# Attention masks of layers one and two: added on VectorE with the row maxima instead of on TensorE

**Trace summary.** One profiled execution on the slowest core, in us unless ns is written; L12 is line 12 of the kernel. 1 busy time (PEld: TensorE's weight loads), 2 busy tenths in 40 slices (PEclk: granted clock), 3 DMA queues, 4 the chain that ended last, 5 costly groups with the idle time before them and its releaser, 6 DMA issues. The chain is left out here.

```text
span 1881.2 us, 35235 instructions
## 1 busy us (share of the span) xinstructions
PE 1832.6 (97%) x13160; PEld 1697.6 (90%) x13160; DVE 1141.9 (61%) x1645; ACT 889.1 (47%) x1336; POOL 148.5 (8%) x180
## 2 busy tenths in 40 slices
PE   6999999999999999999999998999999999999998
PEld 5899998899898778999999788999999999988886
DVE  6555655655665666766556555666666666754445
ACT  6454454445445455454343444555454445433333
POOL 1001101000101100000000000100000000023331
PEclk9999999999999999999999998999999999999999
DMA  7545455565444455655555464665666665666664
GB/s 227 166 140 158 145 156 164 183 182 164 143 137 144 135 179 170 180 180 155 148 155 158 155 193 130 202 191 180 193 197 200 196 194 178 193 204 194 192 192 141
DMA packets 234939, 324.33 MB, mean 172 GB/s; under 512 B 12288, under 2 KB 170260, under 8 KB 234224
## 3 DMA queue, kind: packets, MB, share of 16 engines
q1 hardware_dynamic: 233440, 318.61, 55.3%
q0 software_dynamic: 1136, 4.58, 0.8%
q10 hardware_dynamic: 288, 0.11, 0.0%
HBM read 321.14 MB, written 2.11 MB: 172 GB/s over the span
## 5 line engine op out<-in xcount | busy, mean ns | idle before, releaser
L1701 DVE TENSOR_TENSOR w_low<-raw,w_high 128x1024 fp32r<-128x1024 f32 x603 | 736.7, 1230 | 635.8 <-ACT w_high L1206 634.0
L1206 ACT CAST w_high<-raw 128x1024 fp32r<-128x1024 f32 x603 | 628.1, 1050 | 688.3 <-PE bank L507 360.5
L505 PE MATMUL bank<-hT_high,w_high 128*128 128x256 f32 x2640 | 740.6, 281 | 8.3 <-DVE hT_low L1718 2.8
L507 PE MATMUL bank<-hT_high,w_low 128*128 128x256 f32 x2640 | 733.3, 278 | 0.0
L506 PE MATMUL bank<-hT_low,w_high 128*128 128x256 f32 x2640 | 733.3, 278 | 0.0
L505 PEld LDWEIGHTS bank<-hT_high,w_high 128*128 128x128 f32 x2640 | 498.3, 189 | 13.3 <-issue 3.4
L506 PEld LDWEIGHTS bank<-hT_low,w_high 128*128 128x128 f32 x2640 | 497.7, 189 | 1.3 <-issue 1.2
L507 PEld LDWEIGHTS bank<-hT_high,w_low 128*128 128x128 f32 x2640 | 497.8, 189 | 0.0
L513 PE MATMUL bank<-w_high,yT_high 128*128 128x512 f32 x384 | 152.2, 396 | 3.3 <-POOL yT_low L2496 1.8
L514 PE MATMUL bank<-w_low,yT_high 128*128 128x512 f32 x384 | 150.5, 392 | 0.0
L515 PE MATMUL bank<-w_high,yT_low 128*128 128x512 f32 x384 | 150.4, 392 | 0.0
(11 more groups left out here) (320 smaller groups left out, 2119.5 us busy)
## 6 DMA issues: line engine op xcount, KB each, us to landing
raw<-in_w_up SPq DMA_DIRECT2D x176, 512.0 KB, 4.5
raw<-in_w_in SPq DMA_DIRECT2D x88, 512.0 KB, 3.7
raw<-in_w_down SPq DMA_DIRECT2D x88, 512.0 KB, 4.4
raw<-in_w_swa SPq DMA_DIRECT2D x72, 512.0 KB, 3.7
raw<-in_w_c SPq DMA_DIRECT2D x50, 512.0 KB, 3.8
raw<-in_w_mlao SPq DMA_DIRECT2D x32, 512.0 KB, 3.7
raw<-in_w_swao SPq DMA_DIRECT2D x32, 512.0 KB, 3.7
raw<-in_w_out SPq DMA_DIRECT2D x32, 512.0 KB, 3.6
```

The lines of the kernel that those rows point to most:

```text
L505: nc.tensor.matmul(to, h, act_h[:, chunk, :], start=first, stop=False, skip_group_check=True)
L507: return nc.tensor.matmul(to, l, act_h[:, chunk, :], start=False, stop=last, skip_group_check=True)
L1206: nc.scalar.copy(whi(tile, i, n), raw[s][:, :]).then_inc(high_made, 1)
L1701: v.tensor_tensor(wlo(tile, i, n), raw[s][:, :], whi(tile, i, n).bitcast(F32), ALU.subtract).then_inc(low_made, 1)
```

**Starting point.**

- median of 3 runs: 1879.05 us (1878.17 to 1880.46)
- the profiled execution's own time, its span: 1883.02 us, 1881.2 us
- TensorE busy in the span: 1832.6 us (97%)
- VectorE busy: 1141.9 us (61%)
- ScalarE busy: 889.1 us (47%)
- MLA scores in the trace: from 102.7 to 289.8 us
- SWA scores in the trace: from 454.3 to 669.7 us
- mean granted TensorE clock: 0.994

**Computes.**

```python
# MLA, one block of 128 queries
s = (einsum('bqhd,bkhd->bhqk', qn, k_nope) + einsum('bqhr,bkr->bhqk', qr, k_rope)) * scale
s = jnp.where(key_idx[None, :] <= q_idx[:, None], s, NEG_INF)
p = jax.nn.softmax(s, axis=-1)
out = einsum('bhqk,bkhd->bqhd', p, v)
# SWA: keys of the block before and of its own, window 128, a sink logit per head
s = einsum('bnqhgd,bnkhd->bnhgqk', qb, kw) * (D ** -0.5)
s = jnp.where((diff >= 0) & (diff < 128) & (key_abs >= 0), s, NEG_INF)
m = jnp.maximum(jnp.max(s, axis=-1, keepdims=True), sink)
e = jnp.exp(s - m)
p = e / (jnp.sum(e, axis=-1, keepdims=True) + jnp.exp(sink - m))
o = einsum('bnhgqk,bnkhd->bnqhgd', p, vw)
```

**Change tried.** The two mask matmuls of a pair go. For each pair VectorE first clears one small column (`carry`), then runs four `tensor_tensor_reduce` instructions, one for each head and block of queries: each adds the mask to the scores, writes the sum into `prob` in SBUF and the row maximum into `mx`. ScalarE takes the exponentials in place in `prob`. TensorE may write the next scores as soon as the maxima are taken, and VectorE waits for the transposes of the pair before. The third attention (MoBA) keeps its form.

```diff
-        masks_r = sb("identity_and_masks", [P, 4, P], F32R, a0)
+        masks = sb("masks", [P, 4, P], F32, a0)
...
+        causal_masks = mdiag, masks[:, 0:2, :].rearrange("p b n -> p (b n)")
+        window_masks = mdiag, masks[:, 2:4, :].rearrange("p b n -> p (b n)")
...
-                    after(pe, ml["exp_done"], i - 1)
+                    after(pe, ml["nb_ready"], i - 1)
...
-                            f32mm(to, qr[:, q * P:(q + 1) * P], krz[:, h, 0:nk], False, False)
-                        diagonal = sc[:, h, :].rearrange("p (q b n) -> p q b n", q=2, b=2)[:, :, 0, :]
-                        last = f32mm(diagonal, ident_r, mdiag_twice, False, True)
+                            last = f32mm(to, qr[:, q * P:(q + 1) * P], krz[:, h, 0:nk], False, True)
...
-                        f32mm(sc[:, h, first:first + nk], qs[half, m, q * P:(q + 1) * P], kz[half, i - 1, h, 0:nk],
-                              q == 0, False)
-                for h in range(2):
-                    last = f32mm(sc[:, h, 0:384], ident_r, mask_band, False, True)
+                        last = f32mm(sc[:, h, first:first + nk], qs[half, m, q * P:(q + 1) * P], kz[half, i - 1, h, 0:nk],
+                                     q == 0, True)
...
-                    nc.scalar.activation(prob[:, h, 0:P], sc[:, h, 0:P], ACT.Exp, bias=nb[:, 0, h:h + 1], scale=scale,
+                    nc.scalar.activation(prob[:, h, 0:P], from_[:, h, 0:P], ACT.Exp, bias=nb[:, 0, h:h + 1], scale=scale,
...
+            def masked_maximum(q, h, added):
+
+                cols = slice(0, P) if q == 0 else slice(P, 384)
+                return v.tensor_tensor_reduce(prob[:, h, cols], sc[:, h, cols], added, 1.0, LEAST, ALU.add, ALU.max,
+                                              mx[:, q, h:h + 1])
...
-                v.reduce_max(mx[:, 0, :], sc[:, :, 0:P], axis=AX.X)
-                done(v.reduce_max(mx[:, 1, :], sc[:, :, P:384], axis=AX.X))
+                if added is None:
+                    v.reduce_max(mx[:, 0, :], sc[:, :, 0:P], axis=AX.X)
+                    done(v.reduce_max(mx[:, 1, :], sc[:, :, P:384], axis=AX.X))
+                else:
+                    after(dve, st["pt_ready"], p)
+                    v.memset(carry[:, :], 0.0)
+                    for h in range(2):
+                        for q in range(2):
+                            last = masked_maximum(q, h, added[q])
+                    done(last)
```

More of the change, by code:

```diff
@@ L38 @@
 NEG = -1e30
+LEAST = -3.4e38
 MASK = -2.0 ** 100
@@ L252, in program @@
         sd = sb("sink_distance", [P, 2, 2], F32, att)
+        carry = small[:, 62:63]
         rc = sb("row_rcp", [P, 2, 2], F32, att)
@@ L337, in program @@
         mprev = cst[:, C_MPREV:C_MPREV + P]
-        ident_r = masks_r[:, 0, :]
-        mdiag_twice = masks_r[:, 1:2, :].to_broadcast([P, 2, P])
-        mask_band = masks_r[:, 1:4, :]
+        causal_masks = mdiag, masks[:, 0:2, :].rearrange("p b n -> p (b n)")
+        window_masks = mdiag, masks[:, 2:4, :].rearrange("p b n -> p (b n)")
         pT_row = pT[:, :, :].rearrange("p h n -> p (h n)")
@@ L746, in weighted_values @@
                 last.then_inc(st["o_ready"], 1)
-            pe.wait_ge(masks_made, 1)
             mla_step(0, True, False)
@@ L795, in swa_scores @@
                 after(pe, sw["q_placed"], i)
-                after(pe, sw["exp_done"], p)
+                after(pe, sw["nb_ready"], p)
                 for first, q, nk in ((0, 0, P), (P, 1, SEQ)):
@@ L1271, in chunks_high, with exponentials @@
                     last.then_inc(hh_done, 1)
-            def exponentials(st, p, scale, w=None):
+            def exponentials(st, p, scale, from_):
                 after(act, st["nb_ready"], p + 1)
-                after(act, st["pt_ready"], p)
+                if from_ is sc:
+                    after(act, st["pt_ready"], p)
                 for h in range(2):
-                    nc.scalar.activation(prob[:, h, 0:P], sc[:, h, 0:P], ACT.Exp, bias=nb[:, 0, h:h + 1], scale=scale,
+                    nc.scalar.activation(prob[:, h, 0:P], from_[:, h, 0:P], ACT.Exp, bias=nb[:, 0, h:h + 1], scale=scale,
                                          accum_out=rs[:, 0, h:h + 1])
-                    last = nc.scalar.activation(prob[:, h, P:384], sc[:, h, P:384], ACT.Exp, bias=nb[:, 1, h:h + 1],
+                    last = nc.scalar.activation(prob[:, h, P:384], from_[:, h, P:384], ACT.Exp, bias=nb[:, 1, h:h + 1],
                                                 scale=scale, accum_out=rs[:, 1, h:h + 1])
@@ L1365, in mla_step @@
                 if attend:
-                    exponentials(ml, i - 1, MLA_SCALE)
+                    exponentials(ml, i - 1, MLA_SCALE, prob)
                 if not gated_first:
@@ L1426, in exps @@
                         p = 4 * (i - 1) + m
-                        exponentials(sw, p, SWA_SCALE)
+                        exponentials(sw, p, SWA_SCALE, prob)
                         nc.scalar.activation(es[:, :, :], sd[:, :, :], ACT.Exp).then_inc(sw["sink_exp"], 1)
@@ L1559, in moba_step @@
                 if attend:
-                    exponentials(mb, i - 1, 1.0)
+                    exponentials(mb, i - 1, 1.0, sc)
                 tile(1)
@@ L1740, in roots_in_columns, with row_maxima @@
                 dve.wait_ge(r_done, n)
-            def row_maxima(st, p, scale, sink=None):
+            def masked_maximum(q, h, added):
+                cols = slice(0, P) if q == 0 else slice(P, 384)
+                return v.tensor_tensor_reduce(prob[:, h, cols], sc[:, h, cols], added, 1.0, LEAST, ALU.add, ALU.max,
+                                              mx[:, q, h:h + 1])
+            def row_maxima(st, p, scale, added=None, sink=None):
                 after(dve, st["s_ready"], p + 1)
                 after(dve, st["nb_ready"], p)
-                v.reduce_max(mx[:, 0, :], sc[:, :, 0:P], axis=AX.X)
-                done(v.reduce_max(mx[:, 1, :], sc[:, :, P:384], axis=AX.X))
+                if added is None:
[8 more added lines that the diff above has]
+                    done(last)
                 if sink is None:
@@ L1881, in mla_step @@
                 if attend:
-                    row_maxima(ml, i - 1, MLA_SCALE)
+                    row_maxima(ml, i - 1, MLA_SCALE, causal_masks)
                 if not gated_first:
@@ L1916, in _ @@
             mla_step(0, True, False)
+            dve.wait_ge(masks_made, 1)
             with dve.Fori(1, 8) as i:
@@ L1994, in maxima @@
                               small[:, bass.ds(i * 8 + (2 * m - 8), 2)])
-                        row_maxima(sw, p, SWA_SCALE, s2.unsqueeze(1).to_broadcast([P, 2, 2]))
+                        row_maxima(sw, p, SWA_SCALE, window_masks, s2.unsqueeze(1).to_broadcast([P, 2, 2]))
                 def norm(m):
@@ L2500, in _ @@
             pool.wait_ge(consts_in, 16)
-            g_.tensor_copy(masks_r[:, 0, :], ident)
-            g_.tensor_copy(masks_r[:, 1:3, :], cst[:, C_MDIAG:C_MDIAG + 2 * P])
-            g_.tensor_copy(masks_r[:, 3, :], mdiag).then_inc(masks_made, 1)
+            g_.memset(masks[:, 0, :], 0.0)
+            g_.tensor_copy(masks[:, 1:3, :], cst[:, C_MDIAG:C_MDIAG + 2 * P])
+            g_.tensor_copy(masks[:, 3, :], mdiag).then_inc(masks_made, 1)
             reciprocal_roots(4, 2, RANK, c_ss, 1, c_rstd)
```

**Forecast.** TensorE was taken to set the pace in both attention layers; 8.6 us of removed masks less 3.5 us given back in five waiting pairs made about 5 us, so 1874.0 us, between 1870.0 and 1879.0.

**Outcome.** About level: a run takes 0.21% less time than it did.

The changed kernel took 1875.28 us (median of 14 runs, 1873.81 to 1881.17) against 1879.49 us (median of 14) before: a ratio of 0.9979, 95% interval 0.9972 to 0.9987, so 4 us or 0.2% faster.

The account below looks back on a forecast made before the run.

Parts of the forecast that it names:

- MLA's term: MLA masks on TensorE: 0.12 to 0.15 us each, 16 of them, so removing them gains 1.9 to 2.4 us.
- what a SWA mask holds: SWA masks on TensorE: 0.35 to 0.46 us for each of 16 pairs, so removal gains 5.6 to 7.4 us.
- which pairs have no slack: TensorE waits for divided probabilities in five pairs, 4.1 us in all; for most pairs VectorE's added work lies in gaps.
- what a waiting pair loses: In five waiting pairs added work costs in full and 0.4 us of shorter scores isn't gained: about 3.5 us back.
- exponentials from SBUF: ScalarE's exponentials reading SBUF instead of PSUM: put at no difference.
- The maxima: VectorE's four two-input instructions and small clearing replace two maxima: 0.6 us more by durations, about 0.4 us with overlap.
- the way to slower: Fused instruction at half rate: softmax over 1.5 us longer per pair, about 1887 us; slower by over 0.2% had chance 0.10.

**Why the prediction came out right in size, and which of its steps did not.**

The forecast was 1874.0 us, 5 us faster; measured were 1875.28 us, about 4 us faster (interval 2.4 to 5.3). A step of a loop holds one pair of heads in MLA and four pairs in SWA; the distances below lie between the same transposes of one step and the next. The forecast said that TensorE sets the pace, that taking the masks off it gives 8.6 us, and that 3.5 us come back in five pairs that already wait for the softmax.

**The main cause.** The mask matmuls were cheap, 0.24 us for an MLA pair and 0.35 us for a SWA pair. MLA keeps all of it, since in the changed kernel 2.3 us and more lie between a pair's finished probabilities and their transposes: its loop step went from 26.37 to 26.14 us, 1.9 us for the layer, and with the change in MLA alone it was the same. SWA's loop steps went only from 60.01 to 59.90 us, because the added length of the softmax chain (scores, maxima, exponentials, division) is paid there in nine of twelve pairs. With the masks kept and VectorE's and ScalarE's new work added a step took 60.96 us, 0.95 more. With the masks left out and nothing in their place it took 59.24 us, 0.77 less; a stretch of tile matmuls ran 0.28 us slower in that kernel than in the one before and in the full change, so the masks themselves hold 1.05 us of a step, three pairs' worth, and 1.05 less 0.95 is the 0.1 us that is left. Three pairs of the last SWA step win 0.34 us each, 1.0 us. MLA's 1.9, 0.3 in the SWA loop and 1.0 behind it make 3.2 us of the 4. The remaining 1 us can be noise, as 3.2 lies inside the interval, and no experiment assigns it. Falls of the clock make up little of it: among executions with a mean granted clock of 0.996 the medians are 1879.0 us for the kernel before and 1875.05 for the full change, still 4.0 apart.

**Right: MLA's term.** What the masks hold in MLA was forecast at 1.9 to 2.4 us from their columns; measured were 1.9 us, the lower end.

**Right, at its lower end: what a SWA mask holds.** Forecast at 0.35 to 0.46 us, because part of the distance in the timeline is the drain of the scores. Measured: 0.46 us gone, 0.11 us back at the tile's second matmul, which starts 0.23 us behind the first instead of 0.12; that it bears there what the masks had borne is likely, not shown. 16 times 0.35 are 5.6 us.

**Wrong: which pairs have no slack.** The forecast took five pairs from the list of TensorE's waits and said that the added work of the others lies in gaps. The list counts a wait only beyond the modelled end of the matmul before, which lies 0.28 us behind its start, and leaves out the shortest. In the kernel before, the second pair of a step has its transposes 0.37 us behind the last tile matmul (0.12 us is the pace of a stream) and 0.05 us behind the end of VectorE's last division (538.67 and 0.35 make 539.02), and the timeline names no wait:

```profile
538.67 0.35 DVE L1765 TENSOR_SCALAR prob<-prob,row_rcp 128x256 f32<-128x256 f32 x1
538.70 0.28 PE L507 MATMUL bank<-hT_high,w_low 128*128 128x256 f32 x1
539.07 0.88 PE L543 MATMUL bank<-constants,prob 128*128 128x128 f32 x6
```

In the changed kernel the same pair shows it:

```profile
535.23 0.44 PE L544 MATMUL bank<-constants,prob 128*128 128x128 f32 x2 [0.23 <-DVE prob L1776]
```

So nine loop pairs wait, the first, second and fourth of each of three steps: already in the kernel before, the transposes of each of these nine start 0.05 to 0.06 us behind the last division, those of the third pair 1.5 us behind it and MLA's at least 2.9. The added chain alone cost 0.95 us per step, 2.85 us, where the forecast had 0.4 us in five pairs, 2.0 us.

**Partly wrong: what a waiting pair loses.** The forecast took the 0.4 us of removed masks as lost in every pair that waits. With the masks left out, the second and fourth pair of a step came 0.34 us sooner all the same: their chain starts from a tile that TensorE reaches after the masks, so both move together. Only the first pair of each step loses it, three in the loop and one in the last step: its chain starts from the values of the pair before, ahead of the masks. In the second step its maxima start 6.44 us behind the transposes of the pair before with the masks (510.21 to 516.65) and without them (506.03 to 512.47). There the removed time turns into waiting. In the last step TensorE waits at that place for GpSimd's split of the output rows, 2.0 us instead of 1.4. The forecast's sum has a slip here as well: 0.4 us of added work and 0.4 us of masks not gained are 0.8 us a pair and 4.0 us for five, where it wrote 0.7 and 3.5.

**A cost put at nothing: exponentials from SBUF.** They take 395 and 494 ns instead of 367 and 473, and with their accumulator reads the four of a pair take 0.15 us more (1.87 against 1.72 us from first start to last end). The maxima, forecast at 0.4 us more, took 0.18 us more (the fused instruction of 256 columns 419 ns, where 479 had been assumed). The two together are 0.33 us, close to the 0.4 by luck.

**Not met: the way to slower.** The forecast gave a small chance to a slower kernel, if the fused instruction went at half the rate of VectorE's others. It goes at their rate: 419 ns for 256 columns, against 0.42 us for a plain addition of that size.

**The total: partly luck.** By the distances, 8 times 0.24 and 16 times 0.35 are 7.5 us removed where 8.6 were forecast. Given back were 2.85 us for the longer chain in nine pairs and 4 times 0.35 us in the first pairs of the steps, 4.3 us where 3.5 were forecast: too few waiting pairs and too dear a loss in each nearly cancelled. That leaves 3.2 us against a forecast of 5. The measured 4 us lie nearer to the forecast by the 1 us that nothing here explains.

**What to carry to other kernels.**

Ask of every removed instruction which wait follows it and where that wait's chain starts: it counts in full if the chain starts behind it, and not at all if it starts ahead. Read slack from the end of the producer to the start of the consumer, and from the distances between starts, not from the list of waits: in one pair here it hid 0.25 us. Work moved from the busiest engine to one with 61% load is free only where the result is not awaited; here the same move was free in one layer and cost most of its gain in the loop of the next.

**What the runs showed of the hardware.**

Equal streams of tile matmuls (256 columns, granted clock 1.00) run at one of two paces, about 113.5 or 117.8 ns from start to start, and keep it for a tile or more. Which one a stretch gets came again in a second profile with one exception (near 516 us in the kernel before, where a shorter wait made up for it), and it changed with instructions far ahead of the stretch. The first and the last of the same 47 matmuls in the full change (first fence) and with the change in SWA alone (second):

```profile
481.03 0.28 PE L507 MATMUL bank<-hT_low,w_high 128*128 128x256 f32 x1
...
486.25 0.28 PE L508 MATMUL bank<-hT_high,w_low 128*128 128x256 f32 x1
```
```profile
483.32 0.28 PE L510 MATMUL bank<-hT_low,w_high 128*128 128x256 f32 x1
...
488.74 0.28 PE L511 MATMUL bank<-hT_high,w_low 128*128 128x256 f32 x1
```

They take 5.22 us in the one and 5.42 in the other; with the tile behind them this is 0.28 us, and it accounts for the loop step of 59.90 us in the full change against 60.18 us with the change in SWA alone, whose SWA code is the same. What sets the pace was not found.

TensorE's granted clock fell from 1.00 to 0.50 (2.4 to 1.2 GHz) behind its wait of 2.0 us at 633 us in one execution of the changed kernel, and not behind the same wait in another; it cost 1.6 us. That is nearly as much as the MLA layer won, so a profile of one execution can't show a change of this size in its span. Executions of one kernel differ by such falls: of 57 of the kernel before, 18 had a mean granted clock of 0.993 or 0.994 and took 1881.0 to 1883.4 us, and 37 had 0.996 and took 1877.4 to 1880.0 us. None of 24 executions of the full change was below 0.995; whether the change has a part in that no run here shows.
